# Attention values with the probabilities stationary, keys and a ones column moving, in a two-layer diffusion trunk on eight cores

**Trace summary.** How to read it: one execution, slowest core, us unless ns; L and a number is a source line. 1 busy time by engine, 2 the same in 40 slices (tenths; PEclk the granted TensorE clock), 3 DMA queues, 4 the chain that set the end, 5 groups by cost and what they waited for, 6 DMA issues and landing times.

```text
span 2106.9 us, 31605 instructions; the slowest of 8 cores (2096.5 to 2106.9 us)
## 1 busy us (share of the span) xinstructions
PE 1907.4 (91%) x10353; PEld 799.4 (38%) x10353; DVE 1146.2 (54%) x1508; ACT 1020.9 (48%) x1350; POOL 343.8 (16%) x570
## 2 busy tenths in 40 slices
PE   1699999949999999999999997999999999999996
PEld 0444554413333333323333333444444444444442
DVE  7246667325555555443434344656756756756656
ACT  1365655526666666656666663333423423323321
POOL 1034644520000000000000001211211211211211
PEclk9899999979999999999999998999999999999998
DMA  9645453342544243201010012020220320320211
GB/s 254 170 128 142 140 158 98 89 130 63 124 89 102 67 98 96 58 16 38 6 38 9 6 49 83 21 80 26 95 80 21 101 80 21 100 81 21 80 41 40
DMA packets 61857, 165.32 MB, mean 78 GB/s; under 512 B 8450, under 2 KB 25986, under 8 KB 61442
## 3 DMA queue, kind: packets, MB, share of 16 engines
q1 hardware_dynamic: 56546, 149.41, 23.1%
q0 software_dynamic: 5152, 13.90, 4.3%
q10 hardware_dynamic: 2, 0.01, 0.0%
HBM read 131.82 MB, written 45.36 MB: 84 GB/s over the span
## 4 chain that ended last, share of the span: by engine, by line
PE 64%; DVE 15%; issue 8%; POOL 6%; DMA 3%; SPq 1%; ACT 1%; DVEq 1%; POOLq 0%; ACTq 0%
PE ps_D L897 11%; PE ps_A L731 5%; PE ps_B L731 5%; PE ps_D L911 4%; PE ps_A L835 3%; PE ps_B L835 3%; PE ps_C L835 3%; POOL sb_rt L1773 3%; PE ps_D L721 3%; PE ps_A L1047 2%; DVE sb_tmp L1626 2%; DVE sb_sg L1677 2%; PE ps_A L845 2%; PE ps_B L845 2%; PE ps_C L1047 2%
## 5 line engine op out<-in xcount | busy, mean ns | idle before, releaser
L897 PE MATMUL ps_D<-sb_P,sb_KR 128*128 128x512 bf16 x1104 | 292.1, 384 | 31.0 <-DVE sb_osb L1507 31.0
L1101 ACT ACTIVATE sb_P<-ps_A 128x1024 bf16<-128x1024 f32 x186 | 189.9, 1021 | 139.3 <-PE ps_A L845 137.5
L1101 ACT ACTIVATE sb_P<-ps_B 128x1024 bf16<-128x1024 f32 x185 | 188.9, 1021 | 96.5 <-PE ps_B L845 91.7
L1101 ACT ACTIVATE sb_P<-ps_C 128x1024 bf16<-128x1024 f32 x181 | 184.8, 1021 | 82.3 <-PE ps_C L845 80.0
L1771 POOL TENSOR_SCALAR sb_rt<-sb_ms 128x1 f32<-128x1 f32 x120 | 38.4, 320 | 884.0 <-ACT sb_sq L1102 815.5
L897 PEld LDWEIGHTS ps_D<-sb_P,sb_KR 128*128 128x128 bf16 x1104 | 90.7, 98 | 161.3 <-issue 92.0
L1529 DVE RECIPROCAL sb_rc<-sb_rc 128x512 f32<-128x512 f32 x40 | 134.1, 3353 | 6.7 <-DVE sb_rc L1525 6.5
L731 PE MATMUL ps_A<-sb_hT,sb_W_in 128*128 128x512 bf16 x480 | 110.8, 385 | 13.8 <-DMA sb_W_in<-w_in_g 13.3
L835 PE MATMUL ps_A<-sb_QA,sb_KT 128*128 128x512 bf16 x372 | 111.9, 383 | 10.3 <-DVE sb_mixA L1545 5.1
L911 PE MATMUL ps_D<-sb_P,sb_ones 128*32 128x512 bf16 x1104 | 118.2, 390 | 0.2 <-DVE sb_den_lo L1517 0.2
L835 PE MATMUL ps_B<-sb_QA,sb_KT 128*128 128x512 bf16 x370 | 110.6, 380 | 8.1 <-DVE sb_mixA L1545 7.0
(11 more groups left out here) (249 smaller groups left out, 3288.7 us busy)
## 6 DMA issues: line engine op xcount, KB each, us to landing
sb_X<-xs SPq DMA_DIRECT2D x32, 512.0 KB, 9.4
sb_adar<-w_adaT SPq DMA_DIRECT2D x32, 512.0 KB, 4.0
sb_Y<-xs SPq DMA_DIRECT2D x32, 512.0 KB, 5.3
ys<-sb_Y SPq DMA_DIRECT2D x32, 512.0 KB, 3.5
sb_adas<-w_adaT SPq DMA_DIRECT2D x16, 512.0 KB, 13.0
sb_Wi<-w_inc POOLq DMA_DIRECT2D x8, 768.0 KB, 8.9
sg_d<-sb_sgA SPq DMA_DIRECT2D x10, 512.0 KB, 5.4
qa_d<-sb_qab SPq DMA_DIRECT2D x10, 512.0 KB, 2.7
```

Source lines behind the costliest of these rows:

```text
L897: ins = pe.matmul(Db[:, 0:512], KR[:, 2 * d["pair"] + half, :], pb[:, half * 512:(half + 1) * 512], start=(d["i"] == 0 and half == 0), sto ...
L1101: return act.activation(out=out, in_=in_, func=func, scale=scale, bias=bias)
```

**Old kernel.**

| | us |
|---|---|
| runs, median of three | 2111.8 |
| profiled execution, whole time | 2108.5 |
| its span on the slowest core (core 6) | 2106.9 |
| TensorE busy | 1907.4 (91%) |
| VectorE busy | 1146.2 (54%) |
| ScalarE busy | 1020.9 (48%) |
| first product of attention, first of the gated layer's output | 409.6, 1268.8 |
| value products L897: busy, count | 292.1, 1104 |
| ones products L911: busy, count | 118.2, 1104 |

**Computes.**

```python
h = rmsnorm(x, norm_pre[l]) * (1 + scale) + shift      # shift, scale, gate: SiLU(cond) @ w_ada[l] + b_ada[l]
# layer 0: latent attention, 4 heads, and pooling, side by side
s = einsum('bqhd,bkhd->bhqk', qn, k_nope) + einsum('bqhr,bkr->bhqk', qp, k_pe)
p = softmax(s * 192 ** -0.5, axis=-1)
o_a = einsum('bhqk,bkhd->bqhd', p, v)                  # v = ckv @ w_uv, ckv: 128 values a key
mixed = concat([o_a * silu(gate_a), o_b * silu(gate_b)]); out = mixed @ w_out
# layer 1: gated MLP with 128-token position mixing
u = gelu(u); v = layernorm(gelu(v))
out = (u * (w_s @ v + b_s) * silu(gate)) @ w_out_c
x = x + gate * rmsnorm(out, norm_post[l])
```

**Patch.** Values turned round, and orders and waits elsewhere.

The probabilities become stationary, 128 queries at a time; the keys with a column of ones at their end (129 columns) move. One set of products gives the values and the softmax sum, query-major, in both halves of bank D, which a product with zeros clears first, since four regions accumulate side by side. VectorE inverts four columns, multiplies out of PSUM, TensorE turns the result, VectorE copies it, and `value_out` follows.

Elsewhere: three adaLN sums begin with the first spread row; the gate weights are requested after eight tiles, and the folding inputs after they have landed; VectorE's waits for stores and conditioning rows move to the place of their first use, and the last pooled mix behind the end of the first unit; block 1's `out_one` goes ahead of the gated layer from its own tile MX1; VectorE's and GpSimd's orders in the gated layer change.

```diff
-        KR = at(top, "KR", [128, NTL, 128], BF16)
+        KR = at(top, "KR", [128, NTL, 130], BF16)
...
+        MX1 = at(us0, "MX1", [128, 8, 512], BF16)
...
+        DbO = Db[:].rearrange("p (a n) -> p a n", a=2)[:, :, 0:260].rearrange("p a (c n) -> p a c n", c=2)
...
-            split_at[r + 1] = d
-            sum_at[r + 2 if d["seq"] is None else r + 3] = d
-            value_at[r + 5 if d["seq"] is None else r + 6] = d
+            turn_at[r + 2] = d
+            value_at[r + 4] = d
...
-            ada_at[round_of[step_of[(a // 2 + 1, 10 + 4 * (a % 2))]]] = a
+            ada_at[round_of[step_of[(a // 2 + 2, 10 + 4 * (a % 2))]]] = a
...
+            sp.wait_ge(s_wg, 64)
             sp.dma_start(out=uqT[:], in_=w_uqT).then_inc(s_fold, 16)
...
+            def turn_o(d, g):
+                u = d["u"]
                 take(GN[g])
...
+                pe.wait_ge(s_oe, u + 1)
+                for c in range(4):
+                    ins = pe.transpose(GRPT[g][:, c * 128:(c + 1) * 128], on[u % 2][:, c * 128:(c + 1) * 128], ident[:])
...
                 if d["i"] == 0:
                     take("D0")
+                    take("D1")
+                    for a in range(2):
+                        pe.matmul(DbO[:, a], zer[:, 0:128], zer[:], start=True, stop=False)
                 pe.wait_ge(s_P, n + 1)
                 for half in range(2):
...
+                    for c in range(4):
+                        ins = pe.matmul(DbO[:, c // 2, c % 2, 0:129], pb[:, half * 512 + c * 128:half * 512 + (c + 1) * 128],
+                                        KR[:, 2 * d["pair"] + half, 0:129],
+                                        start=False,
...
-                if r >= 1:
-                    denominators(rounds[r - 1])
...
+            for t in range(4):
+                out_one(1, t)
             turn_x1(0)
...
-            v.wait_ge(s_fq, 2)
+            v.wait_ge(s_fq, 1)
...
+            for a in range(3):
+                v.wait_ge(s_as[a], 16)
+                gemv_one(a, 0)
+            v.wait_ge(s_fq, 2)
...
-            v.wait_ge(s_om, 16 * NB)
+            v.wait_ge(s_xq, 4 * NB)
+            v.wait_ge(s_sq, NB)
             v.wait_ge(s_nk, 64)
...
+                v.reciprocal(out=rcp[u % 2][:], in_=DbO[:, :, :, 128:129]).then_inc(s_rc, 1)
+                v.wait_ge(s_rc, u + 1)
+                if u >= 2:
+                    v.wait_ge(s_sb, u - 1)
+                v.tensor_tensor(out=on[u % 2][:].rearrange("p (a c n) -> p a c n", a=2, c=2), in0=DbO[:, :, :, 0:128],
+                                in1=rcp[u % 2][:].broadcast_to([128, 2, 2, 128]), op=ALU.mult).then_inc(s_oe, 1)
...
+            def turned_copy(d, g):
                 u = d["u"]
                 v.wait_ge(s_sb, u + 1)
...
+                v.tensor_copy(out=onT[u % 2][:], in_=GRPT[g][:, 0:512]).then_inc(s_sbe, 1)
...
-            v.wait_ge(s_lc, 16)
+            first_end = round_of[by_end[0]["end"]]
...
+                if r == first_end + 1:
+                    mix_b(NB - 1)
+                if r in ada_at and ada_at[r] == 0:
+                    v.wait_ge(s_lc, 16)
...
-                if more:
+                if rows:
+                    x1_norm(b + 1, 1)
                     x1_rows(b + 1, 2)
-                    x1_norm(b + 1, 1)
...
-            g.wait_ge(s_ada, 10)
+            g.wait_ge(s_ada, 8)
```

More of the change, by code:

```diff
@@ L455, in build_program @@
                 line.append(group_of[m])
-            for kind, table in (("sum", sum_at), ("value", value_at), ("row", row_at), ("table", {table_at: 0})):
+            for kind, table in (("turn", turn_at), ("value", value_at), ("row", row_at), ("table", {table_at: 0})):
                 if r in table:
@@ L460, in build_program @@
                     line.insert(1, g)
-        for k, kind in enumerate(("sum", "value")):
+        for k, kind in enumerate(("turn", "value")):
             side_group[(kind, NR)] = k + 1
@@ L640, in sync_program @@
                     sp.dma_start(out=MX[:, 0:4, :], in_=ma_d[0]).then_inc(s_mx, 16)
+                    sp.wait_ge(s_V, units[("p", 7)]["end"] + 1)
+                    sp.dma_start(out=MX1[:, 4:8, :], in_=mb_d[1]).then_inc(s_lt, 16)
+                    sp.dma_start(out=MX1[:, 0:4, :], in_=ma_d[1]).then_inc(s_lt, 16)
             def load_y(n):
@@ L901, in values @@
                     freed["D0"] = (s_oe, units[d["key"]]["u"] + 1)
[L903 to L916 removed]
+                    freed["D1"] = (s_oe, units[d["key"]]["u"] + 1)
             pe.wait_ge(s_ktce, 1)
@@ L944, in tensor_program @@
                     values(m)
-            denominators(rounds[NR - 1])
             turn = [0]
@@ L1294, in scalar_program @@
                 m = 4 * b + 4
+                rows = more and b >= 1
                 v_gelu(b, 0)
                 v_gelu(b, 1)
-                if more:
+                if rows:
                     out_square(m)
                 v_gelu(b, 2)
-                if more:
+                if rows:
                     x1_square(m)
@@ L1713, in vector_program @@
                     x1_norm(0, t - 1)
+            x1_rows(1, 0)
             x1_norm(0, 3)
+            x1_rows(1, 1)
+            x1_rows(1, 2)
             even_fill2(0, 0)
+            x1_rows(1, 3)
             even_fill2(0, 2)
+            for t in range(4):
+                x1_norm(1, t)
             for b in range(NB):
                 more = b + 1 < NB
+                rows = more and b >= 1
                 v_stats(b, 0)
+                v_stats(b, 1)
                 v_norm(b, 0)
-                v_stats(b, 1)
                 v_norm(b, 1)
-                if more:
+                if rows:
                     x1_rows(b + 1, 0)
@@ L1908, in gpsimd_program @@
                 root_one(1, t - 1, s_x1q, s_x1r)
+            root_one(0, 4, s_wq3, s_wr)
             root_one(1, 3, s_x1q, s_x1r)
+            root_one(0, 5, s_wq3, s_wr)
+            root_one(0, 6, s_wq3, s_wr)
+            root_one(1, 4, s_x1q, s_x1r)
+            root_one(0, 7, s_wq3, s_wr)
+            for n in range(5, 8):
+                root_one(1, n, s_x1q, s_x1r)
             for b in range(NB):
-                more = b + 1 < NB
+                rows = 1 <= b and b + 1 < NB
                 m = 4 * b + 4
```

208 lines of the change are left out of this document (96 added, 112 removed).

**Predicted.** TensorE was taken to bound the kernel, busy 801.6 of 859.3 us in attention and 741 of 802.9 in the gated layer. Gains of 134.5 + 17 + 11.5 + 40 = 203 from 2108.5 gave 1906 us, range 1872 to 1970.

**Effect.** The kernel now needs 7.6% less time.

The changed kernel takes **1946.05 us** in the median of its four runs (1943.21 to 1964.12) against 2109.62 for the kernel before on the same chip: a ratio of 0.924, 95% interval 0.919 to 0.930. The forecast was 1906 with a range of 1872 to 1970. The sign and the range held; 40 us of the expected 203 did not come. The profiled execution took 1943.21 us with a span of 1941.6.

A forecast was written before the change was run, and what follows sets the result against it.

The forecast's parts named there:

- Values: Attention: eight value products a step at 56 ns each, 4.4 us more over 552 steps.
- Both rivals about the loads: Value products: loads set the pace, 185 us more, 2091, chance 0.07; loads and products in series, 2339, chance 0.04.
- Zeroing, turning, ones: Attention: zeroing D 8.8 us and turning the result 9.0 more; ones products 97.7 and spreading products 17.3 gone.
- The bank of D: Attention unit ends: D held until reciprocal and multiply are done, costing 4 us, bounds 0 and 12.
- First unit and prompts: Attention waits: first unit's 31.0 us falls to 7, gain 24; prompt units' waits go, gain 21.7.
- Start: Before attention: earlier adaLN sums and gate weights remove TensorE's waits, gain 17 us, bounds 4 and 19.
- Into the gated layer: Before the gated layer: block 1's output products fill TensorE's 11.65 us wait, gain 11.5, bounds 6 and 14.
- Block boundaries: Nine gated-layer boundaries: wait falls from 3.4 to about 1.6 us, upper clock kept, gain 40, bounds 7 and 50.
- The third rival: Whole kernel: products and prompt waits deliver, the other edits bring half of 92.5 us, 1952; chance 0.14.
- all four scheduling terms: First unit 24, start 17, into the gated layer 11.5 and block boundaries 40 us, together 92.5.

The follow-up runs named there:

- the 64-column run: Changed kernel with only the last 64 of 129 moving columns in every value product, so values are incomplete: 1908 us in the profiled execution.
- The run that undid VectorE's order: Changed kernel with VectorE's last pooled mix and wait for conditioning rows put back ahead of all attention rounds: 1964.55 us.
- the old order: Changed kernel with VectorE's and GpSimd's order inside the gated layer's blocks put back to that of the kernel before: 1954.86 us.

**Why the prediction came out as it did.**

- **Values.** 56 ns were forecast and 57.5 measured, so the term of +4.4 is +11.0 (552 x (8 x 0.0575 - 0.44)). This 6.6 us is more than the attention stage's whole shortfall of 5.6; the bank of D gave 3.3 back. Both rivals about the loads fell: the loads hide. The forecast's rows were the right ones; the 64-column run shows the mechanism. The Trainium skill, "TensorE: Matmul & The Clock Gate", section "Back-to-back issue gap", has two figures for this: 81 ns for a sustained stream, against which the measurement decides, and an isolated gap of columns/2.4 + 2.5 ns, which as an estimate gives 56.3 for 129 columns and 29.2 for 64 and lies 1.2 to 1.4 ns below the runs.
- **Zeroing, turning, ones.** 40 x 0.23 = 9.2 us each for the first two, forecast 8.8 and 9.0; the ones products and the spreading left as counted.
- **The bank of D.** Forecast 4 us, bounds 0 to 12; the zeroing products waited 0.7 us in all. The hand-over fits under the scores.
- **First unit and prompts.** The wait of 7 us stands where it was put (7.39), and the prompt waits are gone. From trace to trace the wait fell from 31.03 to 7.39, 23.6 us for the 24 forecast. The run that undid VectorE's order lost 18.5, since the wait there is 28.1 and not 31.0: the conditioning rows come sooner by SyncE's new order, a move that the prediction names and gives no term.
- **Start.** 13.9 to 14.7 us for 17. What is missing is the fold: a 1.95 us wait for its inputs, and f32 products 1.5 us slower behind it. The 1 to 8 us had been named and not subtracted.
- **Into the gated layer.** 8.7 for 11.5, inside the bounds; TensorE now waits 2.24 us there for a load of the first mix, and 1.62 and 2.55 for banks that row updates hold, behind which the gated layer's first product runs 5.14 us and not 3.68.
- **Block boundaries: the step that failed.** Forecast 40, bounds 7 to 50; worth 9 by the run that undid it, 13 by stage. The sentence at fault is "Following those operations through I get a wait of about 1.6 us". The order at the end of the chain was followed, and there 0.76 us came (3.38 to 2.62). The further 1 us was to come from a norm placed in a wait of 1.62; that wait only changed its place. VectorE's unbroken work from the first gate to the last was never weighed against the products TensorE has over the same stretch. The second half of the step, that a wait of 1.6 keeps the clock, was right: after waits of 1.15 to 2.0 us all 19 such boundaries of the changed kernel and the two with the spatial products moved ran at 3.45. Both halves hang together, so one wrong microsecond cost three at each boundary. The old price of the products was misread a little as well: the 22.0/4 = 5.5 us takes in the layer's first product (3.68), and the nine boundaries alone took 5.67 on average.

The range held the result because its poor side already counted the boundaries at 7 us. The third rival ("waits stay under new names", 1952) described the outcome better than the forecast, at 0.14. But it halved all four scheduling terms alike, and the trace and the runs show three of them at about three quarters or more and one at a quarter to a third.

**What to carry to other kernels.**

When a wait is to shrink by moving work about on the engine that ends it, add up that engine's work between the two points that matter and compare it with the work of the engine that waits. Inside a stretch without pauses a move shortens the wait by what it takes out of the stretch: 3.0 us taken out of each block brought 36 us over nine boundaries. Moving a root ahead of the stretch brought nothing, and moving a row update with it brought 18 us, but left the wait as long as it was. Where the clock falls behind a wait, as it did here behind 2.6 us (3.45 or 4.9 to 6.3 us for the same products), a forecast needs both cases priced. And a store moved later took along the loads behind it in its queue, here by 5.4 us.

**What the hardware showed that was not expected.**

- Loads of a 128x128 stationary tile that last 98 ns can follow one another every 31 ns, each under products of 64 columns; nothing of them shows on TensorE's path.
- After a boundary wait of 2.6 us, the sixteen products took 4.9 to 6.3 us at all eight boundaries where 0.69 and 0.47 us of idle time stood ahead of it, and 3.45 us at four of eight where 0.2 to 0.5 us stood ahead of it. The same wait does not always cost the same (the first boundary under the old order took 5.14 after 2.25 us with nothing ahead); what decides between the four and the other four stays open.
